# A two-layer trunk on one core: the order inside an attention slot, the opening's split, and the last two output tiles in halves

### What does this kernel compute?

```python
def trunk(x, c, sample):                      # 2048 prompt rows; 32 sample rows
    for i in range(2):
        shift, scale, gate = modulation(c, ada_w[i], ada_b[i])
        h = rms_norm(x, norm_g[i]) * (1 + scale[:, None]) + shift[:, None]
        if i == 0:                            # pooling mixer
            u, g = jnp.split(h @ w_in, 2, axis=-1)
            z = einsum('btgc,gcd->btgd', trailing_mean(u) - u, w_grp) * pool_scale
            y = (z * silu(g)) @ w_out
        else:                                 # 16 heads of 64, 4 kv heads, window of 128
            q, k, v, g = split(h @ w_in)
            s = q @ k.T * 64 ** -0.5 - slope * dist          # masked to the band
            m = maximum(max(s), sink); p = exp(s - m)
            o = (p / (sum(p) + exp(sink - m))) @ v
            y = (o * silu(g)) @ w_out
        x = x + gate[:, None] * y
    return rms_norm(x, final_g), ...          # and the states and windows of the cache
```

### Which lines change?

The order inside a slot is now PV, TR, S, and where a slot's item and the turned one are both prompt items, PLO comes ahead of SM. The special order of a slot with a sample item goes. BI for an item is listed one item earlier. VT is cut into VT (TensorE) and VD (ScalarE and VectorE); in block 0, VD stands behind the slot.

```diff
@@ attention, slot
             out += [("PV", c)] if c is not None else []
-            if a is not None:
-                if self.items[a]["tiles"][0] == 0 and (self.items[a]["g"], self.items[a]["hp"]) != (0, 0):
-                    out.append(("BI", p, self.items[a]["g"], self.items[a]["hp"]))
-                out.append(("S", a))
             early = b is not None and a is not None and not drained and not self.items[a]["sample"] and not self.items[b]["sample"]
             out += [("TR", b)] if early else []
+            out += [("S", a)] if a is not None else []
             out += first + to_norm + second
...
             if drained:
                 out += gate_out + turn + low + soft + high + ex
-            elif a is not None and self.items[a]["sample"]:
-                out += turn + soft + gate_out + ex + high + low
+            elif early:
+                out += gate_out + turn + low + soft + high + ex
             else:
                 out += gate_out + turn + soft + high + ex + low
             out += [("YL", c)] if c is not None else []
             to_norm[:] = [("SR", a)] if a is not None else []
+            if a is not None and self.items[a]["tiles"][0] == 0:
+                after_g, after_hp = divmod(2 * self.items[a]["g"] + self.items[a]["hp"] + 1, 2)
+                out += [("BI", p, after_g, after_hp)] if after_g < GROUPS else []
...
-                    before = [("VT", p, g)] if (what, b) == (("q0", 0) if p else ("q1", 0)) else []
-                    after = [("KS", p, g)] if (what, b) == (("kv", 0) if p else ("q0", 0)) else []
+                    turn_v = (what, b) == (("q0", 0) if p else ("q1", 0))
+                    before = [("VT", p, g)] + [("VD", p, g)] * (p > 0) if turn_v else []
+                    after = [("KS", p, g)] if (what, b) == (("kv", 0) if p else ("q0", 0)) else [("VD", p, g)] if turn_v and p == 0 else []
```

```diff
@@ pool, block 0
-                s.append(("FILL", 2 if i else 0, "o"))
+                s.append(("FILL", 0 if i == 0 else 1 if i % 2 == 0 and i > 2 else 2, "o"))
...
-                s.extend([("FILL", 1, "o"), ("XT", 0, t)])
-                if t < 2:
+                s.extend([("FILL", (0, 2, 2, 1, 1)[t], "o")] + [("HX", 0)] * (t == TILES) + [("XT", 0, t)])
+                if t == 0:
                     s.append(("XS", 0, t))
-            s.extend([("HF", k) for k in range(KT)])
-            s.append(("FILL", 8, "o"))
+            s.extend([("HF", 0), ("HX", 1)] + [("HF", k) for k in range(1, KT)])
             self.split_to(1)
+            s.append(("FILL", 6, "o"))
...
+                if i == 0 and g == 1 and held:
+                    mixed(0, [])
@@ HF on ScalarE (VectorE likewise)
-                    for c, w, v in spans(COLS // 2, COLS // 2):
-                        last = A(h_hi[:, k, c:c + w], x_even[:, k, c:c + w], ACT.Copy, scale=gain[:, 0, k, v:v + 1])
-                    last.then_inc(h_first_hi, 1)
+                    tok = slice(COLS // 2, PART)
+                    A(h_hi[:, k, tok], x_even[:, k, tok], ACT.Copy, scale=gain[:, 0, k, 0:1]).then_inc(h_first_hi, 1)
```

```diff
+    def last_pair(self, p):
+        s = self.steps
+        pair = [self.tile(("aout", n)) for n in (KT - 2, KT - 1)]
+        made = []
+        for half in range(2):
+            for i in range(2):
+                span = (half * PART // 2, PART // 2)
+                made.append(self.unit(p, pair[i], "out", half, n=KT - 2 + i, layer=1, span=span, sq_span=(span[0], sum(span)),
+                                      sq_i=KT - 2 + 2 * half + i, acc_n=KT - 2 + half + i))
+        early = [("FP", p, t, 0, KT - 2) for t in range(2)]
+        first_norm = [("FT", p, 0), ("FT", p, 1), ("NA", p, 2)]
+        for u, behind in zip(made, ([], early, first_norm, [])):
+            self.project(u)
+            if u == made[-1]:
+                s.extend([("FO", p, 0), ("FO", p, 1)])
+            s.append(("E1", u))
+            s.extend(behind)
+        s.extend([("FP", p, 2, 0, KT - 1), ("NA", p, 3), ("FP", p, 3, 0, KT - 1)])
+        s.extend([(kind, p, t) for kind in ("FT", "FO") for t in (2, 3)])
```

More of the change, by code:

```diff
@@ L161, in unit @@
     def unit(self, p, j, kind, b, **more):
-        c0, w = self.blocks(p)[b]
+        c0, w = more.pop("span") if "span" in more else self.blocks(p)[b]
+        if kind == "out" and "sq_i" not in more and b == len(self.blocks(p)) - 1:
+            more.update(sq_i=more["n"], acc_n=more["n"], sq_span=(0, COLS if p == 0 else PART))
         u = len(self.units)
@@ L233, in pool @@
             for t in range(n_tok):
-                s.extend([("FILL", 1, "o"), ("XT", 0, t)])
-                if t < 2:
+                s.extend([("FILL", (0, 2, 2, 1, 1)[t], "o")] + [("HX", 0)] * (t == TILES) + [("XT", 0, t)])
+                if t == 0:
                     s.append(("XS", 0, t))
-            s.extend([("HF", k) for k in range(KT)])
-            s.append(("FILL", 8, "o"))
+            s.extend([("HF", 0), ("HX", 1)] + [("HF", k) for k in range(1, KT)])
             self.split_to(1)
-            s.extend([("XS", 0, t) for t in range(2, n_tok)])
+            s.append(("FILL", 6, "o"))
+            s.extend([("XS", 0, t) for t in range(1, n_tok)])
             s.append(("NA", 0, 0))
@@ L260, in emit, with mixed @@
                 s.append(("E1", u))
+        def mixed(g, late):
+            lower = []
+            j = self.tile(("grp", g))
+            for m in range(2):
+                for u in self.group(p, j, "z", n=2 * g + m, g=g, m=m):
+                    self.project(u)
+                    s.extend(late + lower)
+                    lower = [("E2", late[0][1])] if late and late[0][0] == "E1" else []
+                    late = [("E1", u)]
+            s.extend(late + lower + [("E2", late[0][1])])
         if p == 1:
@@ L265, in pool @@
         for g in range(GROUPS):
+            if g == 0:
+                held = p == 0
             for i in range(2):
@@ L305, in pool @@
                 s.extend([("XL", p + 1, 0), ("XL", p + 1, 1)])
[L306 to L313, removed]
+            if g == 0 and held:
+                s.extend(late)
+            else:
+                mixed(g, late)
             self.early_next(p, 2 * g + 1)
@@ L363, in out_units @@
         top = 3 + len(self.extra_banks(p)) if layer else 3
-        for n in range(KT):
+        for n in range(KT if (layer, p) != (1, PARTS - 1) else KT - 2):
             j = self.tile((name, n))
@@ L477, in attention @@
             plan = begin + plan
-        else:
-            behind = {KT - 2: [("FP", p, t, 0, KT - 2) for t in range(2)]}
         self.out_units("aout", 1, p, plan, behind)
         if p + 1 == PARTS:
[L483 to L486, removed]
+            self.last_pair(p)
 def trunk_kernel(nc, I, O):
@@ L703, in x_halves @@
         def x_halves(p, t):
-            if p:
+            if (p, t) == (0, TILES):
+                return ("dve", "dve")
+            if p or t == TILES - 1:
                 return ("act", "dve")
             return ("act", "act") if t % 2 == 0 else ("dve", "dve")
+        squared_by_dve = [(0, TILES - 1), (0, TILES)]
         xt = [s for s in steps if s[0] == "XT"]
@@ L726, in ft_from, with scaled_at, norm_span @@
                 return 0
-            return KT // 2 if t == 3 else KT - 1
+            return KT - 1 if t >= 2 else KT - 2
+        def scaled_at(p, t, k):
+            return p * KT + k + (2 if p == PARTS - 1 and t >= 2 and k > KT - 2 else 0)
+        def norm_span(p, r):
+            if p < PARTS - 1 or r < 2:
+                return 0, TILES + (p == 0)
+            return (0, 2) if r == 2 else (2, 4)
         def ft_halves(p, t):
-            last = [ps_u[out_unit[(PARTS - 1, 1, n)]["bank"]][:, :] for n in range(KT - 3, KT)]
             if p == PARTS - 1 and t == 2:
-                return last[0], last[1]
-            if p == PARTS - 1 and t == 3:
-                return last[2], ps_o[:, :]
+                first = next(u for u in units if u["kind"] == "out" and (u["p"], u["layer"], u["n"]) == (p, 1, KT - 1))
+                return ps_u[first["bank"]][:, :], ps_u[out_unit[(p, 1, KT - 2)]["bank"]][:, :]
             both = ps_s if ft_bank(p, t) == "s" else ps_t
@@ L771, in summed @@
         def summed(p, r):
[L773 removed]
+            return p + 1 if r == 1 else PARTS + p + r - 1
         def x_row(p, t):
@@ L1089, in _ @@
             nc.tensor.transpose(t_flat[:, 0:R_ALL], prm_rows[0:R_ALL, :], ident[0:R_ALL, 0:R_ALL]).then_inc(prm_turned, 1)
-            for i in range(8):
+            for i in range(7):
                 nc.tensor.matmul(ps_o[:, 0:P], ident[:, :], ident[:, :], start=True, stop=True)
@@ L1155, in _ @@
                     claim("o", (var_ready, norms(p, r)))
[L1156 to L1162, removed]
+                    if p == PARTS - 1 and r >= 2:
+                        stage = 2 * PARTS - 1
+                        t0, t1 = norm_span(p, r)
+                        pe.wait_ge(acc_ready, stage * KT + KT - 3 + r)
```

(101 more changed lines are left out.)

26 lines of the change are left out of this document (15 added, 11 removed).

### What does the profiler show before the change?

One profiled execution on the slowest core, in us unless ns is written; L12 is line 12 of the kernel. 1 busy time (PEld: TensorE's weight loads), 2 busy tenths in 40 slices (PEclk: granted clock), 3 DMA queues, 4 the chain that ended last, 5 costly groups with the idle time before them and its releaser, 6 DMA issues.

```text
span 1545.8 us, 26727 instructions
## 1 busy us (share of the span) xinstructions
PE 1512.7 (98%) x9517; PEld 1282.9 (83%) x9517; DVE 869.2 (56%) x2147; ACT 679.5 (44%) x1527; POOL 438.8 (28%) x410
## 2 busy tenths in 40 slices
PE   8999999999999999999999899999999999999997
PEld 6899997787778777789889898888888888888886
DVE  3656346564556455656666554666646665556652
ACT  4434433223332333235555544555435555455543
POOL 1333531212122212213232341333323333133332
PEclk9999999999999999999999999999999999999999
DMA  9878899997999799953333465335463335643323
GB/s 344 292 275 266 306 305 335 324 360 259 326 314 375 257 324 330 345 173 130 111 111 110 141 242 194 137 137 191 163 203 134 136 134 203 218 152 139 139 83 136
DMA packets 178305, 342.08 MB, mean 221 GB/s; under 512 B 32547, under 2 KB 95363, under 8 KB 177918
## 3 DMA queue, kind: packets, MB, share of 16 engines
q1 hardware_dynamic: 168958, 308.91, 57.4%
q10 hardware_dynamic: 9216, 31.46, 5.1%
HBM read 266.17 MB, written 74.35 MB: 220 GB/s over the span
## 4 chain that ended last, share of the span: by engine, by line
PE 89%; DVE 4%; issue 3%; ACT 2%; POOL 0%; DVEq 0%; ACTq 0%; POOLq 0%
PE ps_u L1082 73%; PE ps_s L1305 4%; PE ps_t L1326 2%; PE ps_o L1349 2%; PE ps_o L1354 2%; PE ps_s L1082 2%; DVE ps_u L1588 1%; DVE silu_g L1618 1%; ACT ps_u L1946 1%; PE ps_t L1373 1%; ACT silu_g L1968 1%; PE ps_s L1281 1%; PE ps_o L1166 0%; PE ps_s L1149 0%; PE ps_t L1149 0%
## 5 line engine op out<-in xcount | busy, mean ns | idle before, releaser
L1082 PE MATMUL ps_u<-h_all_hi,w_hi 128*128 128x512 f32 (+2 forms) x1432 | 517.2, 361 | 2.7 <-DVE silu_g L1618 2.3
L1082 PE MATMUL ps_u<-h_all_hi,w_lo 128*128 128x512 f32 (+2 forms) x1432 | 506.1, 353 | 0.0
L1082 PE MATMUL ps_u<-h_all_lo,w_hi 128*128 128x512 f32 (+2 forms) x1432 | 506.0, 353 | 0.0
L1082 PEld LDWEIGHTS ps_u<-h_all_hi,w_hi 128*128 128x128 f32 x1432 | 270.8, 189 | 53.1 <-DVE silu_g L1618 6.5
L1082 PEld LDWEIGHTS ps_u<-h_all_hi,w_lo 128*128 128x128 f32 x1432 | 271.3, 189 | 37.2
L1082 PEld LDWEIGHTS ps_u<-h_all_lo,w_hi 128*128 128x128 f32 x1432 | 271.2, 189 | 35.1
L2195 POOL TENSOR_TENSOR work<-work,recip 128x512 f32<-128x512 f32 (+2 forms) x136 | 132.9, 997 | 318.4 <-DVE recip L1752 317.3
L1082 PE MATMUL ps_u<-y_hi,w_hi 128*128 128x512 f32 (+1 forms) x584 | 208.9, 358 | 0.8 <-POOL y_lo L2174 0.4
L1082 PE MATMUL ps_u<-y_hi,w_lo 128*128 128x512 f32 (+1 forms) x584 | 206.7, 354 | 0.0
L1082 PE MATMUL ps_u<-y_lo,w_hi 128*128 128x512 f32 (+1 forms) x584 | 206.3, 353 | 0.0
L2052 ACT ACTIVATE work<-work,neg_max 128x256 f32<-128x256 f32 (+1 forms) x272 | 132.1, 487 | 106.9 <-DVE sink_arg L1743 106.9
(11 more groups left out here) (278 smaller groups left out, 2217.1 us busy)
## 6 DMA issues: line engine op xcount, KB each, us to landing
w_hi<-w_hi_kept SPq DMA_DIRECT2D x176, 512.0 KB, 4.0
w_lo<-w_lo_kept SPq DMA_DIRECT2D x176, 512.0 KB, 5.2
chunks<-in_ada_w_dram SPq DMA_DIRECT2D x32, 512.0 KB, 6.4
w_hi_kept<-w_hi ACTq DMA_DIRECT2D x28, 512.0 KB, 4.2
w_lo_kept<-w_lo ACTq DMA_DIRECT2D x28, 512.0 KB, 5.6
w_hi_kept<-fore_hi SPq DMA_DIRECT2D x24, 512.0 KB, 6.7
w_lo_kept<-fore_raw SPq DMA_DIRECT2D x24, 512.0 KB, 8.1
opening<-in_ada_w_dram SPq DMA_DIRECT2D x16, 512.0 KB, 8.7
```

What stands on the lines that cost most here:

```text
L1082: last = nc.tensor.matmul(out, w, x, start=(i == 0), stop=(i == n - 1))
```

### How long did it take before?

| | |
|---|---|
| time, median of three runs | 1550.56 us (1549.59 to 1550.82) |
| the profiled execution: time, span | 1547.65 us, 1545.8 us |
| mean granted TensorE clock | 0.996 |
| TensorE matmul busy | 1512.7 us, 98% |
| TensorE weight load busy | 1282.9 us, 83% |
| VectorE, ScalarE, GpSimd busy | 869.2, 679.5, 438.8 us |
| chain that ended last | PE 89%, DVE 4%, issue 3%, ACT 2% |

### What happened to the run time?

Run time stayed within half a per cent, up by 0.46%.

The kernel got slower: 1556.56 us (median of five runs, 1554.06 to 1560.49) against 1550.56 us, a ratio of 1.0046 with a 95% interval of 1.0031 to 1.0061. The profiled execution took 1556.56 us with a span of 1554.8 us, 9.0 us over that of before. The traced execution of the kernel before (1547.65 us) was faster than each of its five timed runs (1549.07 to 1550.82 us), so the two traces lie further apart than the 7.1 us that the ratio gives.

The account below looks back on a forecast made before the run. TensorE was taken to bound nearly everything touched; 4.5 us in block 0, 1.5 in the opening and 2 at the end sum to 8, cut to 6.5 for other waits: 1544.0 us, range 1539.0 to 1549.5.

Parts of the forecast that it names:

- the first term of the sum: Attention of block 0: operands of the product with v come forward, removing about half of 8.9 us of waits, 4.5 us.
- blocks 1 to 3: Last stretch of attention: TensorE is busy 160.00 of 160.00 us, so the new order has almost nothing to remove.
- The opening: First unit, eight steps of 0.61 us paced by splitting h: a third of each goes, 1.6 us, taken as 1.5.
- The end: The 12.2 us from the last x update: last two tiles in halves shorten the tail 2.3 us, taken as 2.
- The way to the other side: Scores behind turns delay VectorE's queue in some 70 slots, 0.15 us each: TensorE loses 10 us, 1553; chance slower 0.11.

### Why was the prediction wrong: the low part left the exponent's shadow, and the late split held the scores?

**Main cause.** The change puts VectorE's low part of the turned rows (PLO) ahead of the maximum (SM). Before, that work ran while ScalarE took the exponents, in a time when VectorE waited anyway: it lay in their shadow. Over the whole kernel, VectorE's wait for the exponents (us in total, times, longest) is, before and then after:

```profile
DVE denom L1751 <- ACT sink_exp L2053: 81.0, 56, 2.2
```

```profile
DVE denom L1825 <- ACT sink_exp L2135: 123.2, 60, 2.2
```

The sum of the exponents, the gated heads and the evacuations (reading a projection's result out of the bank that TensorE wrote) stand behind that wait in VectorE's queue: it idled up to 2.2 us ahead of the sum and took no later step in that time. The Trainium skill says the same of the queue (PSUM — Partial Sum Buffer, "Engine vs sequencer instructions": the queues of ScalarE, VectorE and GpSimd are strictly first in, first out). The trace agrees, as far as these waits show it.

In the changed kernel it costs only in block 0 of attention, where a unit has 272 columns and the slots follow each other closely. There (690 to 890 us, before and then after; the last number is the wait) it grew from 24.4 to 39.3 us, and TensorE's scores began to wait for maxima and the sample's product with v longer for heads.

```profile
L1751 DVE TENSOR_TENSOR denom<-row_sum,sink_exp 128x4 f32<-128x4 f32 (+1 forms) x24 | 3.9, 161 | 24.6 <-ACT sink_exp L2053 24.4
```

```profile
L1825 DVE TENSOR_TENSOR denom<-row_sum,sink_exp 128x4 f32<-128x4 f32 (+1 forms) x24 | 3.9, 161 | 39.4 <-ACT sink_exp L2135 39.3
```

With the new slot order taken out of the changed kernel, 12.1 us came back (1.0046 to 0.9968 of the time before). With the low part ahead of the maximum put alone into a kernel that has neither the new slot order nor the late split, it cost 16 us (0.9930 to 1.0036), of which 13.1 us lie in block 0 (183.7 to 196.8) and 2.0 behind it. The turns ahead of the scores, put in alone, cost nothing (0.9932), and the sample slot's own order, put back into the changed kernel alone, gave nothing (1.0049).

**Second cause.** The split of the turned v into its high and low part (VD) moved behind its slot in block 0. The turned v lies in the bank that the next scores write, and the kernel makes them wait until it has been read: they stood 1.97 to 1.98 us in each of three groups of heads until VectorE's last read of it. With the split alone put back, 5.9 us came back (1.0046 to 1.0008). Within the intervals, which are about 0.0015 to either side, the two causes add up to the whole loss against the kernel with both put back, 0.9930.

Point by point:

- The step that failed is the first term of the sum: that the low part before the maximum, the heads no longer behind the sample's maximum, and the later split of v "all bring the operands of that product forward" (the product with v) and give 4.5 us. The product of prompt items with v did wait less, 3.5 us instead of 6.2, but that of the sample waited more, 6.9 instead of 3.5. But I followed one consumer and not the queue that feeds it: what was put ahead pushed the maximum, and with it the next heads and scores, back, and what was put behind held a bank. Instead of gaining 4.5 us, block 0 of attention lost 14.8 us in the two traces, 9.9 of them idle and 4.9 a lower clock.
- That blocks 1 to 3 have nothing to gain was right, and they had nothing to lose: VectorE's longer waits for the exponents there, 42.2 - 14.9 = 27.3 us, cost no time, as TensorE was busy 160.00 of 160.00 us in their last stretch before and after.
- The opening was taken as 1.5 us, from a shorter step of the first unit. That step shrank from 0.61 to 0.38 us and the unit took 1.5 us less (3.2 instead of 4.7), just as reckoned. Yet the first scores of attention came 4.1 us earlier. Most of the rest came at places I had not counted: a unit start 1.1 us earlier with fewer fill matmuls, and a wait for the last sum of squares ahead of attention that fell from 2.0 to 0.9 us.
- The end was taken as 2 us; from the first output matmul of block 0 to the end of the span the changed kernel took 1.7 us less (664.5 instead of 666.2).
- The way to the other side, put at 1553 us, had the right engine and the wrong place; that this lay nearer to the 1556.56 us measured is in part luck. I spread 0.15 us over some 70 slots and blamed the scores' place behind the turns. The scores' place alone cost nothing. In block 0 there are 12 slots where the low part comes first, and in 11 of them VectorE's wait for the exponents grew by 0.87 or 1.14 us (1.37 to 2.24, 0.89 to 2.03), close to the 0.96 and 1.22 us of the low part itself. That makes 10.6 of the 14.9 us; the other 4.3 are four slots with a sample item, 1.08 us each.
- The bias listed one item earlier was not in my sum. VectorE's wait for it went from 3.8 to 0.2 us with both causes put back, and what the change has left then makes the kernel 0.7% faster (0.9930, 0.9916 to 0.9945). No kernel had the bias alone, so how much of this is its own is not shown.

### What carries over to other kernels?

A step that sits last on an engine may be filling a wait: before moving it ahead, look at what its engine waits for right behind it, and whether the step's own input is there in time. Follow the move through the whole queue of the engine, not to the one consumer that it is meant to help. A bank is held until its last reader has gone by, so where the next write waits for that reader, a read that is put off is a write that is put off.

### What did the runs show of the hardware that I had not expected?

Short waits can cost twice. In the kernel after, scores wait 1.98 us until 740.54 us for the late split of v. Windows around that wait, with the granted clock third from the right:

```profile
736.40:740.40 4.00, 2.16 (x18) 2.01 (x16) 2.62 (x9) 2.81 (x8) 0.74 (x1) 1.00 0.01 2
740.90:744.30 3.40, 3.40 (x21) 3.17 (x20) 1.93 (x13) 0.99 (x5) 1.06 (x3) 0.50 0.84 287
744.40:747.80 3.40, 3.40 (x29) 3.40 (x28) 0.78 (x3) 1.49 (x7) 1.61 (x2) 1.00 0.05 18
```

TensorE, busy 2.16 of 4.00 us, then runs fully busy at 0.50 of its clock, 1.2 of 2.4 GHz: the projection's matmuls start 0.22 to 0.23 us apart there and 0.12 to 0.13 us apart in the next stretch. The Trainium skill (TensorE: Matmul & The Clock Gate, "Part 1: The HAM clock gate") tells of these two levels, set by how busy TensorE has been. The rows agree on the levels.

The price is seen without it: with the slot order put back and the late split left in, TensorE is busy 180.5 us in block 0 with the same 1545 matmuls that take 176.7 us with the split put back too. Of the 6.8 us between those two stretches (190.5 and 183.7), 3.8 us are thus clock and only 3.0 us are waits.

But not every such wait is followed by a fall. Of the three waits for the split in the kernel after, the one until 740.54 us was; those until 793.10 and 844.19 us, just as long, were not. Nor does idle time alone tell the price: with only the split put back, TensorE idled 16.5 us in block 0 and stood at half clock for 6.8 us; with only the slot order put back, it idled 10.0 us and stood there for 17 us (both in steps of 0.4 us). Even ahead of attention, where the steps of all the changed kernels are the same, their traces show none, one or two stretches at half clock, each giving away about 1.7 us, and the first scores start anywhere from 688.1 to 691.4 us. What decides it is not shown here. A gain of 2 us, read from one trace of each kernel, may thus be one stretch of half clock more or less.
